# The key products of the expert decode given to GpSimd, and queries, scores and four picks drawn into the first head

### What is the reference?

```python
def peer_ffn(xn, w_q, sub_keys, u_tab, v_tab):
    q = (xt @ w_q).reshape(T, PEER_HEADS, 2, PEER_HALF)
    scores = jnp.einsum('thpd,hpnd->thpn', q, sub_keys)
    s_top, i_top = lax.top_k(scores, PEER_TOPK)
    cand = s_top[:, :, 0, :, None] + s_top[:, :, 1, None, :]
    cand_idx = i_top[:, :, 0, :, None] * PEER_NKEYS + i_top[:, :, 1, None, :]
    f_s, f_i = lax.top_k(cand.reshape(T, PEER_HEADS, PEER_TOPK * PEER_TOPK), PEER_TOPK)
    experts = jnp.take_along_axis(cand_idx.reshape(T, PEER_HEADS, PEER_TOPK * PEER_TOPK), f_i, axis=-1)
    gates = jax.nn.softmax(f_s, axis=-1)
    def blk(args):                      # per block of 128 tokens
        xc, ec, gc = args
        hid = jax.nn.gelu(jnp.einsum('td,ted->te', xc, u_tab[ec]), approximate=False)
        return jnp.einsum('te,ted->td', gc * hid, v_tab[ec])
```

### Which lines change?

GpSimd does the four key products of the decode (two halves for each dense tile); each stands in its program behind the gather of a given position (`PLACED`), and VectorE's reduction stands in `decoded`, one or two positions behind the comparison. Queries 4 to 7 with their scores move from head 1 to head 0, and queries 20 to 23 from head 2 to head 1. Four of the sixteen picks, and the expert search of head 1 (`top_experts(1)`, before ahead of head 0), move into head 0. The comparison of the second dense tile's first half moves from head 2 to head 1. The 32 hidden parts of the sweep's first pairs start at position 34 instead of 40.

```diff
@@ -51,7 +51,8 @@
 GATES_BY = 4
 AHEAD = 4
 HID_PARTS = 8
-HID_FROM, HID_TO = 2 * TOPK + 8, GATES_BY * TOPK
+HID_FROM, HID_TO = 2 * TOPK + 2, GATES_BY * TOPK
+PLACED = [(1, 13), (1, 15), (2, 1), (2, 3)]
 SHORT = TOPK + 8 * (TOPK - 1)
 SWEEP_FROM = GATES_BY * TOPK
 PICKS = [(2, 0), (2, 1), (1, 0), (1, 1), (2, 2), (2, 3), (1, 2), (2, 4), (1, 3), (2, 5), (1, 4), (2, 6), (1, 5), (2, 7),
@@ -1112,6 +1113,15 @@
                 else:
                     hold("v_acc", r + 1 - TOPK * (XH - 1))
 
+            def place_keys(n):
+
+                t, hh = ((2, 0), (2, 1), (1, 0), (1, 1))[n]
+                pool.wait_ge(sem("ranks_hot"), n + 1)
+                o4 = DEC[t].rearrange("p (w k j) -> p w k j", w=8, j=TOPK)
+                keys = KEYF[t][:, 128 * hh:128 * hh + 128].rearrange("p (w j) -> p w j", w=8).unsqueeze(2) \
+                    .broadcast_to([P, 8, TOPK, TOPK])
+                nc.gpsimd.tensor_tensor(o4, o4, keys, ALU.mult).then_inc(sem("keys_hot"), 1)
+
             pool.wait_ge(sem("o_tp"), T)
             pool.wait_ge(sem("gdn_out"), T)
             for g in range(2 * PH):
@@ -1123,6 +1133,8 @@
                     pool.indirect_dma_start(ROW[r % RN], None, uv_rows,
                                             bass.IndirectOffsetOnAxis(ap=EXPERT[g % 3][:, s:s + 1], axis=0)) \
                         .then_inc(sem(f"row{r % RN}"), 16)
+                    if (g, s) in PLACED:
+                        place_keys(PLACED.index((g, s)))
 
         @block.scalar
         def _(act):
@@ -1237,28 +1249,36 @@
             scores(1)
             gates(0)
             rms(1)
-            gates(1)
             row_weight(0, 0)
             row_weight(0, 1)
             rms(2)
+            row_weight(0, 2)
             root(1)
             root(2)
-            row_weight(0, 2)
-            row_weight(0, 3)
+            for s in (3, 4, 5):
+                row_weight(0, s)
             normed(1)
             normed(2)
-            for s in (4, 5, 6):
+            for s in (6, 7, 8):
                 row_weight(0, s)
+            gates(1)
             queries(2)
-            row_weight(0, 7)
+            row_weight(0, 9)
             scores(2)
-            for s in (8, 9, 10):
-                row_weight(0, s)
-            queries(3)
+            row_weight(0, 10)
             row_weight(0, 11)
-            scores(3)
-            for s in range(12, TOPK):
-                row_weight(0, s)
+            for n in (3, 4):
+                queries(n)
+                scores(n)
+            row_weight(0, 12)
+            queries(5)
+            row_weight(0, 13)
+            scores(5)
+            row_weight(0, 14)
+            queries(6)
+            scores(6)
+            row_weight(0, 15)
+            queries(7)
             act.wait_ge(sem("out_mm"), T)
             for g in range(1, 2 * PH):
                 for s in range(TOPK):
@@ -1269,20 +1289,16 @@
                     if g < XH:
                         diag(g, s)
                     if g == 1:
-                        if s:
-                            scores(3 + s)
-                        if s == 12:
+                        scores(7 + s)
+                        if s == 8:
                             normed(3)
-                        queries(4 + s)
-                        if s == 14:
+                        queries(8 + s)
+                        if s == 11:
                             picked_gates(2)
-                    if g == 2:
-                        if s < 5:
-                            scores(19 + s)
-                        if s < 4:
-                            queries(20 + s)
-                        if s == 3:
+                        if s == 13:
                             picked_gates(1)
+                    if (g, s) == (2, 0):
+                        scores(23)
                     if 2 <= g < 4:
                         spread_j(2 * (TOPK * (g - 2) + s) + 1)
                         g_copy(2 * (TOPK * (g - 2) + s))
@@ -1442,7 +1458,7 @@
                     ins.then_inc(sem("picks"), 1)
                 v.drain()
 
-            def decode(t, first=0, last=2):
+            def decode(t, first):
 
                 if first == 0:
                     ij = RANKIJ[t].rearrange("p (h w k) -> p h w k", w=2, k=TOPK)
@@ -1458,22 +1474,21 @@
                     v.tensor_tensor(ijf[:, :, 1, :], ijf[:, :, 1, :], RANK8, ALU.add)
                     v.tensor_scalar(ijf[:, :, 0, :], ijf[:, :, 0, :], 1.0, 0.0, ALU.subtract, ALU.max)
                     v.drain()
-                for hh in range(first, last):
-                    o3 = DEC[t].rearrange("p (k j) -> p k j", j=TOPK)
-                    v.tensor_tensor(o3, over_cols(RANKF[t][:, 128 * hh:128 * hh + 128], TOPK), over_rows(iota, P), ALU.is_equal)
-                    v.drain()
-                    o4 = DEC[t].rearrange("p (w k j) -> p w k j", w=8, j=TOPK)
-                    keys = KEYF[t][:, 128 * hh:128 * hh + 128].rearrange("p (w j) -> p w j", w=8).unsqueeze(2) \
-                        .broadcast_to([P, 8, TOPK, TOPK])
-                    v.tensor_tensor(o4, o4, keys, ALU.mult)
-                    v.drain()
-                    for w in range(2):
-                        dst = PICK[t][:, IP + P * w + HALF * hh:IP + P * w + HALF * (hh + 1)].rearrange("p (h k) -> p h k", k=TOPK)
-                        src = DEC[t].rearrange("p (h w k j) -> p h w k j", w=2, k=TOPK, j=TOPK)[:, :, w, :, :]
-                        ins = v.tensor_reduce(dst, src, AX, ALU.add)
-                    if hh == 1:
-                        ins.then_inc(sem("decoded"), 1)
-                    v.drain()
+                hh = first
+                o3 = DEC[t].rearrange("p (k j) -> p k j", j=TOPK)
+                v.tensor_tensor(o3, over_cols(RANKF[t][:, 128 * hh:128 * hh + 128], TOPK), over_rows(iota, P), ALU.is_equal) \
+                    .then_inc(sem("ranks_hot"), 1)
+
+            def decoded(t, hh):
+
+                dve.wait_ge(sem("keys_hot"), (0 if t == 2 else 2) + hh + 1)
+                for w in range(2):
+                    dst = PICK[t][:, IP + P * w + HALF * hh:IP + P * w + HALF * (hh + 1)].rearrange("p (h k) -> p h k", k=TOPK)
+                    src = DEC[t].rearrange("p (h w k j) -> p h w k j", w=2, k=TOPK, j=TOPK)[:, :, w, :, :]
+                    ins = v.tensor_reduce(dst, src, AX, ALU.add)
+                if hh == 1:
+                    ins.then_inc(sem("decoded"), 1)
+                v.drain()
 
             def pick_gates(t):
                 dve.wait_ge(*since("pick_exps", 1 if t == 2 else 2))
@@ -1571,7 +1586,6 @@
             top_experts(0)
             residual(1)
             rms(1)
-            top_experts(1)
             for g in range(2 * PH):
                 gate(g)
                 for s in range(TOPK):
@@ -1586,27 +1600,41 @@
                         add_sums()
                     if r and (r - 1 < TOPK or r - 1 >= TOPK * XH):
                         acc((r - 1) // TOPK, (r - 1) % TOPK)
-                    if (g, s) == (0, 1):
+                    if (g, s) == (0, 2):
                         residual(2)
+                    if (g, s) == (0, 3):
                         rms(2)
-                    if (g, s) == (0, 3):
+                    if (g, s) == (0, 4):
                         normed(1)
                         normed(2)
+                    if g == 0 and s in (5, 6, 7):
+                        top_experts(1, s - 5)
+                    if g == 0 and s in (11, 12, 14, 15):
+                        pick(*PICKS[(11, 12, 14, 15).index(s)])
                     if (g, s) == (1, 4):
                         top_experts(2)
                     if 2 <= g < 2 * PH - 1 and s in (3, 5, 7):
                         top_experts(g + 1, s // 2 - 1)
                     if g == 1:
-                        pick(*PICKS[s])
+                        if s < 12:
+                            pick(*PICKS[4 + s])
+                        if s == 10:
+                            decode(2, 0)
+                        if s == 12:
+                            decoded(2, 0)
+                            decode(2, 1)
                         if s == 13:
-                            decode(2)
+                            decoded(2, 1)
+                            pick_gates(2)
+                        if s == 14:
+                            decode(1, 0)
                         if s == 15:
-                            pick_gates(2)
                             picked_t(2)
                     if (g, s) == (2, 0):
-                        decode(1, 0, 1)
+                        decoded(1, 0)
+                        decode(1, 1)
                     if (g, s) == (2, 2):
-                        decode(1, 1, 2)
+                        decoded(1, 1)
                     if (g, s) == (2, 6):
                         pick_gates(1)
                     if (g, s) == (2, 15):
@@ -1774,26 +1802,22 @@
             normed(1, 2)
             normed(2, 2)
             query(2)
-            score(2)
```

(27 more changed lines are left out.)

### Where does the old version spend its time?

The page is one execution under the profiler, slowest core; times in us unless marked ns, Lnnn a source line. Parts: engine busy times, 40 slices in busy tenths (PEclk is TensorE's granted clock), DMA queues, the critical chain, the costliest instruction groups (busy, mean ns, idle before and its releaser), DMA issues.

```text
span 1811.9 us, 20351 instructions
## 1 busy us (share of the span) xinstructions
PE 1651.4 (91%) x6986; PEld 1127.5 (62%) x6986; DVE 1186.1 (65%) x2718; ACT 504.4 (28%) x1217; POOL 423.1 (23%) x400
## 2 busy tenths in 40 slices
PE   6999799998895996787689999999999999999994
PEld 3444577788554785656566666666666666666651
DVE  4633443533476889878987767667666666675766
ACT  3214122222122222588752212122111211211212
POOL 0000645435012111012222222222222222222221
PEclk9999899999997998999899999999999999999997
DMA  9000000003249443368689999999999999999996
GB/s 336 1 1 1 1 1 1 1 1 148 73 166 367 140 140 120 136 255 303 237 325 411 404 410 388 367 394 379 394 392 366 396 383 394 398 358 389 386 360 272
DMA packets 80551, 452.74 MB, mean 250 GB/s; under 512 B 7360, under 2 KB 12736, under 8 KB 38976
## 3 DMA queue, kind: packets, MB, share of 16 engines
q0 software_dynamic: 36992, 268.46, 38.6%
q1 hardware_dynamic: 43456, 182.98, 26.0%
HBM read 440.92 MB, written 10.49 MB: 249 GB/s over the span
## 4 chain that ended last, share of the span: by engine, by line
PE 74%; DVE 14%; DMA 3%; issue 3%; ACT 2%; POOL 2%; DVEq 1%; ACTq 0%; SPq 0%; POOLq 0%
PE PS L1734 23%; PE PS L1748 23%; PE PS L764 5%; DMA R<-in_uv_rows,SMALL 3%; PE PS L909 3%; PE PS L917 2%; PE PS L1719 2%; PE PS L921 2%; DVE R L1512 2%; PE PS L1677 2%; DVE H L1538 2%; DVE R L1501 2%; PE PS L1712 2%; PE PS L790 2%; PE PS L774 1%
## 5 line engine op out<-in xcount | busy, mean ns | idle before, releaser
L1123 POOL DMA_INDIRECT R<-in_uv_rows,SMALL x256 | 279.6, 1092 | 1065.4 <-DVE H L1538 779.3
L1734 PE MATMUL PS<-MIXT,R 128*128 128x256 f32 x2048 | 458.6, 381 | 0.0
L1748 PE MATMUL PS<-R,R1B 128*128 128x512 f32 x1024 | 452.5, 595 | 4.2 <-DMA R<-in_peer_v 4.2
L1734 PEld LDWEIGHTS PS<-MIXT,R 128*128 128x128 f32 x2048 | 389.4, 191 | 77.8 <-issue 28.7
L1748 PEld LDWEIGHTS PS<-R,R1B 128*128 128x128 f32 x1024 | 195.6, 191 | 225.8 <-issue 217.4
L1538 DVE SCALAR_TENSOR_TENSOR H<-R,SMALL,H 128x1024 f32<-128x1024 f32 x224 | 286.6, 1279 | 3.6 <-ACT SMALL L1130 3.5
L1177 ACT ACTIVATE SMALL<-SMALL 128x1 f32<-128x1 f32 x256 | 52.0, 203 | 779.7 <-DVE SMALL L1512 779.6
L1512 DVE CUSTOM_DVE_ANT_1 R<-R,MIXT 128x1024 f32<-128x1024 f32 x128 | 156.2, 1221 | 55.1 <-DMA R<-in_uv_rows,SMALL 54.5
L1512 DVE CUSTOM_DVE_ANT_0 R<-R,R1B 128x1024 f32<-128x1024 f32 x128 | 156.4, 1222 | 53.8 <-DMA R<-in_uv_rows,SMALL 51.8
L1552 DVE TENSOR_TENSOR R1B<-MIXT,R1A 128x256 f32<-128x256 f32 x64 | 27.2, 425 | 168.0 <-PE PS L1748 154.7
L1712 PE MATMUL PS<-R 128*128 128x128 f32 x512 | 76.5, 299 | 40.9 <-DVE R L1505 28.2
(11 more groups left out here) (272 smaller groups left out, 1952.8 us busy)
## 6 DMA issues: line engine op xcount, KB each, us to landing
R<-in_u_keys SPq DMA_DIRECT2D x64, 1024.0 KB, 9.5
R<-in_peer_v SPq DMA_DIRECT2D x64, 1024.0 KB, 8.8
R1A<-in_peer_wq SPq DMA_DIRECT2D x2, 4096.0 KB, 24.8
g_spill<-R1A SPq DMA_DIRECT2D x2, 4096.0 KB, 17.3
CONST<-g_spill SPq DMA_DIRECT2D x16, 512.0 KB, 11.6
R1A<-in_w_in SPq DMA_DIRECT2D x4, 1152.0 KB, 10.3
R1A<-in_w_out SPq DMA_DIRECT2D x2, 2048.0 KB, 10.2
R<-in_uv_rows,SMALL POOLq DMA_INDIRECT x256, 9.0
```

Of the source, the lines that this page charges most:

```text
L1123: pool.indirect_dma_start(ROW[r % RN], None, uv_rows, bass.IndirectOffsetOnAxis(ap=EXPERT[g % 3][:, s:s + 1], axis=0)) \
L1734: ins = mm(PS[:, 4 + n % 4, 2 * P * i:2 * P * (i + 1)], u[:, i, k, :], N2TD[:, k, :], start=k == 0, stop=k == KD - 1)
L1748: ins = mm(PS[:, 2 * c + half, :], w[:, i, c, :], vd[:, i, 512 * half:512 * half + 512], start=False, stop=n == PAIRS - 1 and i == 1)
```

### How long did it take before?

| what | value |
|---|---|
| median of three runs | 1813.07 us (1811.97 to 1816.04) |
| the profiled execution's own time | 1813.73 us |
| its span in the profile | 1811.9 us |
| PE busy | 1651.4 us (91%) |
| DVE busy | 1186.1 us (65%) |
| ACT busy | 504.4 us (28%) |
| POOL busy | 423.1 us (23%) |

### What was expected?

VectorE was taken to set the pace of head 1, while in head 0 gathers fill the DMA queues to 0.87. Heads 0, 1 and 2 sum to +10 − 19 − 6 = −15 us, so 1798 us, range 1786 to 1811.

### Faster or slower?

New time over old: 0.9953, so close to no change.

| | before | after | ratio (95% interval) |
|---|---|---|---|
| median, timed side by side | 1816.04 us (7 runs, 1811.97 to 1818.40) | 1807.08 us (7 runs, 1802.92 to 1809.47) | 0.9953 (0.9940 to 0.9966) |
| span of the profiled execution | 1811.9 us | 1805.9 us | |

The account below looks back on a forecast made before the run.

Parts of the forecast that it names:

- head 0 ending 10 later: Head 0: four picks and one search, 31 us, come in against 16.6 us idle and a first dot about 4 earlier.
- head 1 19 shorter: Head 1: loses 27 us of picks and two key products, gains a comparison of about 3.5 and a wait of about 4.
- head 2 6 shorter: Head 2: without four queries, a comparison and two products, against some GpSimd waits and earlier hidden parts, 6 us less.
- head 1 was the place to relieve: Head 1: VectorE sets the pace, busy 113.85 of 127 us, with TensorE at 109.67.
- GpSimd's products cost VectorE one wait of 4 us: Head 1: a GpSimd product takes about 5.3 us; the first tile's second half has only a dot to hide it.
- head 0's idle time would swallow its load: Head 0: VectorE's 16.6 us idle and a first dot about 4 us earlier absorb part of 31 us of load.
- TensorE's extra queries fit into its idle 20 us of head 0, barely: Head 0: the queries added on TensorE fit its 20 us of idle time, barely.
- The strongest way to the other side: GpSimd products twice as long delay gathers; queries and scores stretch head 0 by 25 us: 1819 us; slower overall 0.12.

### Why the direction was right and the size was not

The prediction was −15 us: head 0 ending 10 later, head 1 19 shorter, head 2 6 shorter. Measured were −9 us in the medians. By the trace, counted from the residual add ahead of head 0 (it stands ahead of everything that the change moves on VectorE) to the first dot of head 4, the terms are +14.1, −15.9 and −8.4, and head 3 +0.6: −9.6 us. Three steps failed: what GpSimd's products cost VectorE (one wait of about 4 us forecast in head 1, 13.5 us measured in heads 1 and 2), how much of its new load head 0 would hide (21 us forecast, 17 measured), and that the drawn queries fit into idle time, so that every move could be added up by itself.

**The main cause of the gain is the pair: picks taken into head 0 together with the queries that make up for them.** Neither half pays. The draw (TensorE and ScalarE do queries 4 to 7 with their scores in head 0, 20 to 23 in head 1) alone made the kernel slower, 1827.74 us (ratio to before 1.0058, 1.0037 to 1.0080). VectorE's new order alone, with four picks and the search in head 0, all products on VectorE and no draw, also made it slower, 1822.11 us (1.0037, 1.0024 to 1.0051). Both together, still without GpSimd, gave 1804.84 us (0.9939, 0.9925 to 0.9952). The draw alone puts three queries of 6.91 us on TensorE ahead of its first weighted sum of head 1, and the next gathers wait behind that; VectorE's new order alone makes head 0 as long as with the draw (80.64 and 80.98 us), but then TensorE stands idle for 27.40 us at the end of head 0, the picks of head 1 wait 16.6 us for their scores, and head 1 takes 140.37 us instead of 123.46. A part of that is the clock: after the idle time TensorE's first weighted sum of head 1 took 3.78 us at a granted clock of 0.50, the next 1.88. In the change VectorE's four picks and TensorE's queries run side by side in the same 34.5 us at the end of head 0 (VectorE busy 31.62, TensorE 30.38). What the search, the moved comparison and the earlier hidden parts give each was not tried alone.

**That head 1 was the place to relieve** was right. Without the four picks and with its scores ready at its first position, it fell from 140.99 to 125.05 us.

**The step that GpSimd's products cost VectorE one wait of 4 us** failed. The duration itself was right: 5.3 us were forecast from a smaller product, and the four took 4.53 to 5.45. The wait was right too: 4.40 us. Missing was that VectorE's tensor_scalars stand still while GpSimd's product runs. A tensor_scalar of 16 columns took 1.62 instead of 0.21 us, another 3.78 instead of 0.23, a group of four 5.29 instead of 1.11, each until the product ended: 1.4 + 3.6 + 4.2 = 9.1 us. With the wait that is 13.5 us, against four products of 2.29 us with their gaps of 0.07, 9.4 us, that VectorE was spared. With a second pass of GpSimd behind the fourth product the group took 8.71 us, although no data tied it to that pass. With the products back on VectorE the stretch from the residual add to the end of head 3 was 3.6 us shorter (398.68 against 402.26); the medians, 1804.84 against 1807.08 us, have intervals that overlap. So this part of the change was no gain. The two instructions of 1.62 and 3.78 us stand in head 1 and cost it 5.0 us, more than the 3 by which it fell short of the forecast.

The Trainium skill, page "SBUF — State Buffer", section "Who interferes with whom", says that tensor_scalar can, when its operands meet certain conditions, enter a mode that takes the port pair shared with GpSimd, that whoever issues first has the pair for the whole instruction, and that the other engine fully blocks; this trace agrees, with 3.78 us for an instruction of 0.23 that came behind GpSimd's product. The same section says that a VectorE instruction with at most one SBUF input and outside those modes does not contend; here too the trace agrees, for a pair of max instructions took 0.48 us while the first product ran, as it did without one.

**The step that head 0's idle time would swallow its load, so that it ends 10 us later,** came out 4 us short. Of the 31 us put in, 17 were hidden and not 21. The search hid in part: it sits at positions 5 to 7 of the head's 16, where VectorE had been waiting for gathers. Counted from the residual add, the first dot came 7.5 us earlier (4.81 against 12.33) and the dot behind the search, at position 8, still 3.1 us earlier (40.35 against 43.44). From there to its end head 0 took 17.2 us more (45.22 against 28.02), for picks of 22.4. The picks could not use that idle time, because their scores exist only from about position 10 on; from position 11 to the end of head 0 VectorE had had 3.4 us of idle time before the change (12.5 of 15.9 us busy), and each of the four positions with a pick took 7.9 to 8.5 us, with 1.0 us of waiting for gathers in all.

**The step that TensorE's extra queries fit into its idle 20 us of head 0, barely,** failed by itself: three of the four take 6.91 us each, 20.7 us, and the fourth and the scores come on top. With the draw alone head 0 took 5.3 us more and head 1 7.1. The picks, which lengthen head 0 for their own sake, covered it. When two of the four picks went back to head 1, head 0 became 9.9 us shorter, but head 1 gave 6.4 of them back in its first three positions, waiting behind TensorE, and the two picks themselves came on top: 1811.18 us against 1804.84. So adding the moves up one by one, as the prediction did, was wrong in kind: one move's load was another move's cover. The sum gives the draw no share in head 1, where it turned out to be worth 16.9 us beside VectorE's new order (140.37 against 123.46).

**Head 2, 6 us shorter by forecast,** was 8.4 shorter, in spite of the 4.2 us for which its first tensor_scalars stood still. With the draw alone it gained only 1.7 us (105.40 against 107.11), with VectorE's new order alone, all products on VectorE, 6.1 (101.03), and with both 10.0 (97.09). So the larger part is VectorE's decode work that left head 2: a comparison with its preparation and one product, which stood there from 726.19 to 732.52 us before. Handing the products to GpSimd took 1.7 us of it back.

**The strongest way to the other side** was that GpSimd's products take twice as long beside a busy VectorE and hold back the gathers behind them. It named the wrong victim: the products took 4.53 to 5.45 us where 5.3 were forecast, and VectorE stood still beside GpSimd. The gathers behind the products did no harm: between 600 and 830 us the waits list none of VectorE for a gather.

### What carries over to other kernels?

When two engines meet in a stage, move their work together and test each move alone as well: here the two halves were 0.4 and 0.6% losses and both together a 0.6% gain. Before handing VectorE's work to GpSimd, list the tensor_scalars that VectorE will issue in that time; each may last until GpSimd's instruction ends, the profile shows it as a long instruction and not as a wait, and a reader finds it by comparing the mean of one with its length elsewhere. Idle time can only be filled by work whose inputs exist at that position: count the idle time behind the point where they do, not that of the whole stage.

### What did the runs show of the hardware?

- A VectorE tensor_scalar of 16 columns took 0.23 us elsewhere and up to 3.78 us beside a two-input GpSimd product of 2048 columns, until the product ended; the wait is booked as busy time of VectorE.
- The product of 2048 columns took 5.43 to 5.45 us on GpSimd where a dot of VectorE (1.22 us, two inputs) overlapped its start, 4.53 where none did, and 2.29 on VectorE. That the dot is the reason for the 0.9 us was not tried.
- A second pass on the same tile with a single broadcast column as the other input took 3.60 us, less than the 4.53 of the pass with the keys; why was not tried.
- Where TensorE stood idle for 27.40 us, with a granted clock of 0.50 from 580 to 600 us, its next weighted sum of four matmuls took 3.78 us; the one behind it took 1.88.
